# Chunk matrices and inverses in one stage, and the recurrence, its group norm, the output projection and the gated embedding in one block

**Profiler page.** One profiled execution on the slowest core, in us unless ns is written; L12 is line 12 of the kernel. 1 busy time (PEld: TensorE's weight loads), 2 busy tenths in 40 slices (PEclk: granted clock), 3 DMA queues, 4 the chain that ended last, 5 costly groups with the idle time before them and its releaser, 6 DMA issues. The chain is left out here.

```text
span 2396.6 us, 31766 instructions
## 1 busy us (share of the span) xinstructions
PE 2106.2 (88%) x12817; PEld 1048.7 (44%) x12817; DVE 978.7 (41%) x1779; ACT 430.3 (18%) x847; POOL 254.7 (11%) x203
## 2 busy tenths in 40 slices
PE   6989887769898998877988987887979699999998
PEld 3553435534354343553433442454624444444442
DVE  1049678532105867753224462266321521111112
ACT  1020440111102044012031333231110200000000
POOL 0020500100002040010001660320000000000000
PEclk9999998889999999888989998888989799999999
DMA  4125110021213511002111101111034389999997
GB/s 160 66 104 193 45 38 24 30 88 36 95 67 124 172 42 38 29 25 88 35 64 48 50 9 57 66 54 54 20 106 166 152 364 421 422 422 422 422 421 294
DMA packets 63469, 331.44 MB, mean 138 GB/s; under 512 B 7280, under 2 KB 9840, under 8 KB 34672
## 3 DMA queue, kind: packets, MB, share of 16 engines
q1 hardware_dynamic: 63344, 329.69, 35.8%
HBM read 322.59 MB, written 6.29 MB: 137 GB/s over the span
## 5 line engine op out<-in xcount | busy, mean ns | idle before, releaser
L422 PE MATMUL ps<-store,side_ring 128*128 128x512 f32 x824 | 408.3, 628 | 23.3 <-DMA side_ring<-in_w_out 9.1
L422 PEld LDWEIGHTS ps<-store,side_ring 128*128 128x128 f32 x824 | 149.3, 197 | 208.1 <-issue 179.8
L2459 PE MATMUL ps<-expert_ring,xe 128*64 128x512 f32 x1024 | 224.8, 597 | 2.8 <-DVE back L2568 1.7
L335 PE MATMUL ps<-store,side_ring 128*128 128x512 f32 x384 | 170.8, 608 | 1.9 <-DVE store L301 1.9
L422 PE MATMUL ps<-store 128*128 128x512 f32 x256 | 122.6, 637 | 24.4 <-DMA store<-in_w_merge 23.9
L2459 PEld LDWEIGHTS ps<-expert_ring,xe 128*64 128x64 f32 x1024 | 73.3, 138 | 150.9 <-issue 148.8
L335 PEld LDWEIGHTS ps<-store,side_ring 128*128 128x128 f32 x384 | 74.9, 196 | 96.7 <-issue 94.7
L2487 PE MATMUL ps<-expert_ring,store 128*64 128x512 f32 x512 | 113.2, 600 | 1.4 <-DVE store L2544 1.4
L1539 PE MATMUL ps<-store,weight_ring 128*128 128x512 f32 x256 | 110.7, 593 | 1.9 <-DVE store L301 1.9
L422 PEld LDWEIGHTS ps<-store 128*128 128x128 f32 x256 | 51.8, 205 | 92.9 <-issue 66.9
L2531 DVE SCALAR_TENSOR_TENSOR x<-ps,mod,x 128x512 f32<-128x512 f32 x64 | 48.1, 751 | 107.9 <-PE ps L2436 103.6
(11 more groups left out here) (431 smaller groups left out, 3212.5 us busy)
## 6 DMA issues: line engine op xcount, KB each, us to landing
expert_ring<-in_w_expert SPq DMA_DIRECT2D x192, 1024.0 KB, 16.4
mixed<-in_w_ada SPq DMA_DIRECT2D x24, 1024.0 KB, 5.4
side_ring<-in_w_attn SPq DMA_DIRECT2D x32, 512.0 KB, 3.6
side_ring<-in_w_rwkv SPq DMA_DIRECT2D x20, 512.0 KB, 4.3
weight_ring<-in_ple_gate SPq DMA_DIRECT2D x16, 512.0 KB, 4.0
store<-in_w_merge SPq DMA_DIRECT2D x16, 512.0 KB, 3.9
side_ring<-in_w_conv SPq DMA_DIRECT2D x12, 512.0 KB, 3.6
gates_before<-gated SPq DMA_DIRECT2D x16, 256.0 KB, 2.0
```

The source lines that it names most:

```text
L335: last = nc.tensor.matmul(ps[:, u, :], ring[:, u, k, :], src[:, k, :], start=(k == 0), stop=(k == kt - 1))
L422: ins = self.nc.tensor.matmul(self.ps[:, self.banks[j % banks], :], self.ring[:, j % self.slots, k, :], self.src[:, k, :], start=(k == 0), ...
L2459: last = nc.tensor.matmul(ps[w, 2 * ep + half, :], xe[:, ep, k, :], ring[:, unit % SLOTS, k2, S * half:S * half + S], start=(k == 0), stop ...
```

**Timings so far.**

| what | value |
|---|---|
| time, median of 3 runs | 2395.83 us |
| the profiled execution's own time, and its span | 2398.35 us, 2396.6 us |
| TensorE busy, share of the span | 2106.2 us, 88% |
| VectorE, ScalarE, GpSimd busy | 978.7, 430.3, 254.7 us |
| mean granted TensorE clock, share of full | 0.933 |
| layer 0: first chunk matrix taken by VectorE starts | 381.99 us |
| layer 0: last copy of the recurrence's result ends | 488.02 us |
| granted clock in 384 to 404, 411 to 439, 508 to 520, 520 to 542 us | 0.95, 0.96, 0.50, 0.94 |

**Reference program.**

```python
S, D, RWKV_HEADS, HEAD_DIM = 512, 1024, 6, 64
def step(state, inp):
    r_t, w_t, k_t, v_t, kk_t, a_t = inp
    sa = jnp.einsum('bhvk,bhk->bhv', state, -kk_t)
    state = (state * w_t[:, :, None, :]
             + sa[..., None] * (kk_t * a_t)[:, :, None, :]
             + v_t[..., None] * k_t[:, :, None, :])
    return state, jnp.einsum('bhvk,bhk->bhv', state, r_t)
...
mean = jnp.mean(y, axis=-1, keepdims=True)          # per token and head
var = jnp.mean(jnp.square(y - mean), axis=-1, keepdims=True)
y = ((y - mean) * lax.rsqrt(var + GN_EPS)).reshape(B, S, RWKV_WIDTH) * ln_g + ln_b
bonus = jnp.sum(r * k * r_k, axis=-1, keepdims=True) * v
y = (y + bonus.reshape(B, S, RWKV_WIDTH)) * jax.nn.silu(g)
...
y = jnp.concatenate([y_a, y_b, y_c], axis=-1)       # y_a is the RWKV branch
x = x + y @ w_out[i]
gate = jax.nn.sigmoid(rms_norm(x, ple_norm_g[i]) @ ple_w_gate[i])
x = x + gate * (p[i] @ ple_w_proj[i])
```

**Modification.** The chunk matrices and the inverses become one stage: the four units that the inverse reads come first, then ScalarE takes the twelve turned units, and VectorE takes the twelve masked ones between the steps of its substitution. The six projection tiles are multiplied between the masked units; their sums are staged by ScalarE and added by VectorE, and GpSimd adds none. The class `Inverse` holds the operations of the former `invert`, split into methods with the same instructions. The recurrence, the group norm, the projection, the norm and the gated embedding share one block. All eight projection weights have a slot of their own, and the gate's weights go to a part of `raw` that is free once the recurrence ends. The variances of the group norm lie in 128x128 instead of 96x512, gain and bias are folded with the gate, and the projection waits for one channel tile at a time. Two constants go and two come; each norm begins with a small square root on ScalarE.

```diff
+    strip = i[None, :] % 32
+    parts["head_strip"] = np.concatenate([(strip[:, 0:32] == 2 * j + i[:, None] // HD) * 1.0 for j in range(RP)], axis=1)
+    parts["strip_spread"] = np.concatenate([(strip.T == 2 * j + i[None, :] // HD) * 1.0 for j in range(RP)], axis=1)
...
-    parts["level"] = wide([m for s in range(6) for m in (lower[s], upper[s], lower[s])])
-    parts["not_first"] = two(1 - (lower[0] | upper[0]))
...
+                warm(nc, M, stack, ACT.Sqrt)
...
+def warm(nc, M, stack, function):
+
+
+    nc.scalar.activation(buffer(nc, stack, "warm", [P, 1])[:, :], M.c("eps"), function)
...
+def chunk_inverses(nc, M, by_channel, by_token, low, inner, padded, inv_t, lanes, inv_d, half, gates, side, added):
...
+    lows = [(low, pick(ac), pick(bc), "strict", c2) for c2 in pairs]
+    turned = [(target, pick(src), eye, None, c2) for c2 in pairs for target, src in zip(by_token, (vc, bc, kc))]
+    masked = [(target, pick(lhs), pick(rhs), mask, c2) for c2 in pairs for target, lhs, rhs, mask in zip(
+        inner, (kc, bc, kc), (ac, rc, rc), ("strict_T", "incl_T", "incl_T"))]
...
+    turned_bank, masked_bank = (lambda n: 4 + n % 2), (lambda n: n % 4)
...
+                for n, unit in enumerate(lows):
+                    products(unit, low_bank(n)).then_inc(s["low_made"], 1)
+                for n, unit in enumerate(turned):
+                    if n >= 2:
+                        pe.wait_ge(s["turned_taken"], n - 1)
+                    products(unit, turned_bank(n)).then_inc(s["turned_made"], 1)
+                for n, unit in enumerate(masked):
+                    pe.wait_ge(s["low_taken"], min(n + 1, 4))
+                    if n >= 4:
+                        pe.wait_ge(s["masked_taken"], n - 3)
+                    products(unit, masked_bank(n)).then_inc(s["masked_made"], 1)
+                    if n >= 3:
+                        side.multiply(pe, side.products * (n - 2) // 9)
+                side.multiply(pe, side.products)
+                pe.wait_ge(s["masked_taken"], len(masked))
+                pe.wait_ge(s["turned_taken"], len(turned))
+                inverse.corners(pe)
+
+            @block.scalar
+            def _(act):
+                for n, (target, _, _, _, c2) in enumerate(turned):
+                    act.wait_ge(s["turned_made"], n + 1)
+                    nc.scalar.activation(target[:, 2 * c2:2 * c2 + 2], bank(turned_bank(n)), ACT.Copy).then_inc(s["turned_taken"], 1)
+                nc.scalar.activation(gates, gates, ACT.Silu).then_inc(s["gated"], 1)
+                side.take(act, len(side.tiles))
+                inverse.keep_half(act)
+                inverse.keep_corner(act, lambda out, src: nc.scalar.activation(out, src, ACT.Copy), 0)
+
+            @block.vector
+            def _(dve):
+                own = Own(dve, s["dve"])
+
+                def take(unit, b):
+                    target, _, _, mask, c2 = unit
+                    out = target[:, 2 * c2:2 * c2 + 2].rearrange("p c j t -> p (c j) t")
+                    made = bank(b).rearrange("p c j t -> p (c j) t")
+                    m = M.c(mask)[:, 0:CH].unsqueeze(1).broadcast_to([P, 2 * RP, CH])
+                    return nc.vector.tensor_tensor(out, made, m, ALU.mult)
+
+                for n, unit in enumerate(lows):
+                    dve.wait_ge(s["low_made"], n + 1)
+                    take(unit, low_bank(n)).then_inc(s["low_taken"], 1)
+                dve.wait_ge(s["low_taken"], len(lows))
+                dve.wait_ge(s["padding"], 1)
+                inverse.spread_out(own)
+                steps = [1 + (B32 - 2) * n // len(masked) for n in range(len(masked) + 1)]
+                for n, unit in enumerate(masked):
+                    inverse.substitute(own, steps[n], steps[n + 1])
+                    dve.wait_ge(s["masked_made"], n + 1)
+                    take(unit, masked_bank(n)).then_inc(s["masked_taken"], 1)
+                inverse.gather_back(dve, own)
+                for n, (target, made) in enumerate(added):
+                    dve.wait_ge(s["side_taken"], n + 1)
+                    nc.vector.tensor_tensor(target, made, target, ALU.add).then_inc(s["added"], 1)
+                inverse.keep_corner(dve, lambda out, src: nc.vector.tensor_copy(out, src), 1)
...
+            state, xs, sa = sbt("state", [P, 2, RP, HD]), sbt("xs", [P, 2, RP, CH]), sbt("sa", [P, 2, RP, CH])
+            with together(nc):
...
+                normed = group_norm(nc, M, y, bonus, z[:, R_G:R_G + 3, :], proj, emb, embedded, at, bt, kt_[:, 0, 0:P], col,
+                                    (s["y_ready"], NCH), (s["embed_landed"], 32))
+                finish(normed, (s["y_ready"], NCH))
...
+def group_norm(nc, M, y, bonus, gate, proj, emb, embedded, sq, scaled, rstd, col, ready, landed):
+
+
+    ps = M.ps
+    row = lambda j: slice(32 * j, 32 * j + 32)
+    with phase(nc, mean_made=0, centred=0, squared=0, var_made=0, inv_ready=0, root=0, spread=0, embed_made=0, embed_kept=0,
+               normed=0, dve=0) as (block, s):
+        @block.tensor
+        def _(pe):
+            pe.wait_ge(*ready)
+            for j in range(RP):
+                nc.tensor.matmul(ps[:, j, :], M.c("head_ones"), y[:, j, :], start=True, stop=True).then_inc(s["mean_made"], 1)
+
+            def embed(j):
+                for k in range(2):
+                    last = nc.tensor.matmul(ps[:, 4 + j, :], proj[:, j, k, :], emb[:, k, :], start=(k == 0), stop=(k == 1))
+                last.then_inc(s["embed_made"], 1)
+
+            pe.wait_ge(*landed)
+            embed(0)
+            for j in range(RP):
+                pe.wait_ge(s["squared"], j + 1)
+                for q in range(TT):
+                    last = nc.tensor.matmul(ps[row(q), 3, 0:P], M.c("head_strip")[:, row(j)], sq[:, j, q * P:(q + 1) * P],
+                                            start=(j == 0), stop=(j == RP - 1), tile_position=(0, 32 * q))
+            last.then_inc(s["var_made"], 1)
+            embed(1)
+            pe.wait_ge(s["root"], 1)
+            for j in range(RP):
+                for q in range(TT):
+                    last = nc.tensor.matmul(ps[:, q, j * P:(j + 1) * P], M.c("strip_spread")[row(q), j * P:(j + 1) * P],
+                                            rstd[row(q), :], start=True, stop=True, tile_position=(32 * q, 0))
+            last.then_inc(s["spread"], 1)
+            for j in range(2, BEFORE):
+                embed(j)
+            pe.wait_ge(s["embed_kept"], BEFORE)
+
+        @block.scalar
+        def _(act):
+            def keep(j):
+                act.wait_ge(s["embed_made"], j + 1)
+                nc.scalar.activation(embedded[:, j, :], ps[:, 4 + j, :], ACT.Copy).then_inc(s["embed_kept"], 1)
+
+            for j in range(RP):
+                act.wait_ge(s["centred"], j + 1)
+                nc.scalar.activation(sq[:, j, :], y[:, j, :], ACT.Square).then_inc(s["squared"], 1)
+            keep(0)
+            act.wait_ge(s["inv_ready"], 1)
+            nc.scalar.activation(rstd, rstd, ACT.Sqrt).then_inc(s["root"], 1)
+            for j in range(1, BEFORE):
+                keep(j)
+
+        @block.vector
+        def _(dve):
+            own = Own(dve, s["dve"])
+            V = nc.vector
+
+            def shift(j):
+                own.mark(V.scalar_tensor_tensor(out=bonus[:, j, :], in0=bonus[:, j, :], scalar=col("ln_b", j), in1=gate[:, j, :],
+                                                op0=ALU.add, op1=ALU.mult))
+
+            def scale(j):
+                dve.wait_ge(s["centred"], j + 1)
+                own.mark(V.scalar_tensor_tensor(out=scaled[:, j, :], in0=y[:, j, :], scalar=col("ln_g", j), in1=gate[:, j, :],
+                                                op0=ALU.mult, op1=ALU.mult))
+
+            shift(0)
+            for j in range(RP):
+                dve.wait_ge(s["mean_made"], j + 1)
+                V.scalar_tensor_tensor(out=y[:, j, :], in0=ps[:, j, :], scalar=-1.0 / HD, in1=y[:, j, :],
+                                       op0=ALU.mult, op1=ALU.add).then_inc(s["centred"], 1)
+            scale(0)
+            scale(1)
+            dve.wait_ge(s["var_made"], 1)
+            own.step(V.tensor_scalar(rstd, ps[:, 3, 0:P], 1.0 / HD, 64e-5, ALU.mult, ALU.add))
+            V.reciprocal(rstd, rstd).then_inc(s["inv_ready"], 1)
+            scale(2)
+            shift(1)
+            shift(2)
+            own.settle()
+            dve.wait_ge(s["squared"], RP)
+            dve.wait_ge(s["spread"], 1)
+            for j in range(RP):
+                spread = ps[:, 0:TT, j * P:(j + 1) * P]
+                own.step(V.tensor_tensor(y[:, j, :].rearrange("p (q n) -> p q n", q=TT),
+                                         scaled[:, j, :].rearrange("p (q n) -> p q n", q=TT), spread, ALU.mult))
+                V.tensor_tensor(y[:, j, :], y[:, j, :], bonus[:, j, :], ALU.add).then_inc(s["normed"], 1)
+    return s["normed"], 0
...
                 for j in range(n):
-                    if j >= 4:
```

(82 more changed lines are left out.)

370 lines of the change are left out of this document (193 added, 177 removed).

**Outcome.**

| | before | after |
|---|---|---|
| time, median | 2395.87 us (2395.74 to 2397.53, 4 runs) | 2344.07 us (2341.69 to 2345.67, 4 runs) |
| the profiled execution's own time, and its span | 2398.35 us, 2396.6 us | 2344.44 us, 2342.6 us |
| mean granted TensorE clock | 0.933 | 0.943 |

A forecast was written before the change was run, and what follows sets the result against it. Engines taking turns, VectorE and TensorE with a barrier and weight transfer between, were taken to set the time. Savings of 7 and 19 us make 26 us per layer, 52 us in both, plus perhaps 3 us: 2341 us, range 2326 to 2356 us.

The forecast's parts named there:

- the tail: Group norm to end of projection, each layer: projection starts near 501 us and ends near 521.5 us, 19 us earlier.
- the joined stage: Chunk matrices and inverses as one stage, each layer: inverses end near 441 us, not 448.18 us, 7 us earlier.
- no transfer to wait for: Ahead of the projection: with its weights there beforehand, the first product's wait from 508.13 to 516.86 us goes.
- a reciprocal: In the group norm: on a quarter of the columns, about 1 us and not 3.35 us.
- The affine tail: Group norm behind the spread: 1.4 us to the first tile rather than 7 us.
- the projection's start: First projection product in the first layer: near 501 us, where it had waited until 516.86 us.
- each product at 0.86 us: Projection on TensorE: 24 products at 0.86 us each, ending near 521.5 us.
- TensorE's part: Joined stage: 20 us of units, some 26 us of side products, 2 or 3 us for cold start and bank waits.
- the end of the stage: Joined stage after about 430 us: transposes back, corners and six additions, some 2.5 us of these open; about 10.5 us.
- the substitution and the side products: Inverses of the kernel before: VectorE's substitution is just as long as the side products, 28.96 us.
- The small terms: Constant data and table loads, fewer or moved off the wait: perhaps 3 us more gained.
- The strongest way to the other side: Joined stage: dense product mixture keeps TensorE at half clock, adding 45 us, 19 us net per layer: 2434 us; slower: 0.02.

**Why the prediction was right.**

The prediction said 2341 us, with a range of 2326 to 2356 us; the kernel took 2344.07 us. The main cause of the 51.8 us is the tail of each layer, where the projection no longer waits: the block that joins recurrence, group norm, projection and gated embedding gained 17.9 us in the first layer and 15.9 us in the second, and the joined stage of chunk matrices and inverses 9.5 and 8.8 us.

**The tail was forecast at 19 us in each layer.** From the recurrence's last copy to the last projection tile it gained 18.9 us in the first layer, and most parts came out as argued: no transfer to wait for (8.6 us), a reciprocal of 0.95 us and not 3.35 us, a barrier less (1.1 us). The affine tail did not. It is the scaling and shifting of the group norm behind the spread, and of its 7 us only 1.4 us, up to the first of three tiles, were to lie open. From its first operation to the first product it was 4.2 us (484.11 to 488.27 us), and all three tiles were done before that product. The sum held all the same by luck: the prediction's own terms (8.7 us of wait, 2.4 us of the reciprocal, 1 us of a barrier, 5.6 us of the affine tail) put the projection's start at 499.2 us on the time axis of the kernel before, it wrote 501 us, and it was 500.9 us.

Runs confirm both halves of the tail, the early weights and the shorter group norm. With the weights asked for only after the group norm, behind the embedding's operands, the layers took 9.1 and 9.2 us longer and the kernel 2361.12 us. With the former arithmetic of the group norm but early weights, each layer took 8.9 to 9.1 us longer and the kernel 2356.8 us. In the second layer the gain was 2 us smaller, because there the kernel before had waited less: its weights came 8.0 us after the group norm, not 8.7 us, and its first products found the clock at half for a shorter time (22.31 us for the 24 products, not 23.74 us). One layer had been taken for both. The barrier ahead of the recurrence also became 0.4 to 0.8 us longer.

**What the prediction had not priced is the clock.** It put each product at 0.86 us, the rate at full clock; that was right, but it did not say why the old 23.74 us would become 20.84 us, so it met these 2.9 us without a reason. After TensorE's former idle time of 15.7 us, 8.7 us of it behind the group norm's last operation, the granted clock was 0.50 (1.2 GHz) for the first 5.5 us; after the new idle time of 1.0 us it is 1.00 (2.4 GHz) from the first product on. With the weights late but first in the queue, an idle time of 3.5 us was enough to bring the 0.50 back for 5.5 us. So the clock comes back only with early weights and the short group norm together: either one alone leaves a pause, and pays about 2.7 us for the clock beside the pause itself. The Trainium skill describes this in "TensorE: Matmul & The Clock Gate", section "HAM oscillation — how this bites in real kernels": waits for transfers between groups of products let the clock drop, and the next group starts slow. The traces here agree, with 0.50 after pauses of 3.5, 7.3 and 7.4 us (the second a wait for VectorE and not for a transfer) and 1.00 after 1.0 us.

**The joined stage was forecast at 7 us in each layer and gave 9.5 and 8.8 us.** TensorE's part was well sized: 48.6 us forecast from the first chunk matrix to the last side product (the products of the six projection tiles), 50.6 us measured (376.30 to 426.86 us). The mis-sized term is the end of the stage behind it, 10.5 us forecast and 7.7 us measured (426.86 to 434.59 us). VectorE sets it, busy for 7.61 of the last 7.80 us: its transposes back begin at 423.83 us, 3 us ahead of the end of the side products, and the six additions (3.70 us) and the last copies of corners follow. The corner products, at full clock 1.71 us for each half and not 2.77 us, are done before VectorE needs them. The rest of the difference is that the first chunk matrix starts 2.5 us behind the prepared operands, where the forecast had 3.5 us. The prediction also treated the substitution and the side products as equally long and did not say that VectorE's share held 6 us of stalls beside GpSimd's additions. They matter for what the gain is. With the additions moved to VectorE and nothing else changed, the kernel before already took 2384.73 us and not 2396.19 us, 5.6 us less in each layer; joining the stage then gave 3.5 us on top. With the additions left on GpSimd, joining gives 11.6 us, since TensorE then sets the pace and VectorE's stalls fall into its waits. The change does both, and in the joined stage moving the additions takes 2.5 us away again, as they stand ahead of the last corner: the changed kernel with the additions on GpSimd took 2336.14 us.

**The small terms nearly cancelled.** The prediction hoped for 3 us from fewer constants and from table loads off the wait. In the first norm the two traces differ by 2.8 us: its first operation on ScalarE starts at 12.75 us and not 14.08 us, the load for the square root precedes the squares, and VectorE's last step starts at 21.70 us and not 24.48 us. But this step also moves from run to run, with nothing changed there: it starts at 23.34 to 24.48 us in the three kernels with the former norm and at 21.70 to 23.00 us in the five with the new one, so the gain is nearer 1.5 us. Between the layers 2.0 us were lost instead: 48 semaphores are cleared at the end of the joined block where there were 22, which takes 3.2 us and not 1.8 us from the last addition to the next operation of ScalarE, and there the table load of 1.28 us ahead of the squares lies as open as it did behind them. These two were read from the traces and not tried by themselves.

**The strongest way to the other side did not come.** It was a joined stage at half clock. The dense mixture of small and large products kept the granted clock at 1.00 from 381.5 to 426.8 us, without a gap on TensorE.

**What to carry to other kernels.**

When a stage ends in a chain of small operations and the next one starts with a transfer, ask for the weights a stage earlier and shorten the chain in the same step; price the clock with the pause. Here each step alone left 9 us of a layer's 18 us on the table, 2.7 us of them for the clock. Work that slows another engine should lie where that engine waits anyway: on GpSimd the same six additions cost 5.6 us beside VectorE's substitution in a stage of its own and saved 2.5 us in the joined stage, where TensorE set the pace. A larger block moves its clearing of semaphores to its end, where it lies open, so count it.

**What the runs showed of the hardware.**

- A GpSimd addition of 128x512 in fp32 (1.27 us) stretched a VectorE operation with both inputs in SBUF from 0.40 to 1.37 us. The Trainium skill's "GPSIMD Engine Reference", section 1 "Specifications", says that GpSimd shares its SBUF interfaces with VectorE and contends with VectorE instructions that have two SBUF inputs. The trace agrees, and shows about 1 us of VectorE's time for one addition. A transpose, which reads one tile, was not stretched: 1.94 us beside an addition and 1.88 us without.
- TensorE's clock was at half for 5.5 us after an idle time of 3.48 us, no less than after 7.41 us, and at full after 1.01 us. The price is not fixed: the same 24 products took 23.4 to 23.9 us after idle times of 3.4 to 7.6 us, but 22.3 to 23.7 us after 15.0 to 15.7 us, and 20.84 us at full clock.
- With 1.0 MB of other operands ahead of the weights in the same queue, TensorE started 5.4 us after the weights were asked for, and without them 2.4 us after.
- A stretch of 1260 us that no run changed but for its first few microseconds varied by 6.7 us between profiled executions, more than several of the differences that the kernels were built to show; the joined stage, with the additions on VectorE, lasted 60.8 to 62.0 us in all ten of its measured passes.
